# Reordering VectorE's work behind three short projections and around the residual

### What is the reference?

```python
h = rmsnorm(x, norm_mix_g)
z = h @ w_in                       # one projection, its columns split below
a_u, a_v, b_b, b_c, b_x, c_q, c_k, c_v, d_z, gates = split(z)
y_a = gmlp_spatial_gate(a_u, a_v, ...) @ w_a_out         # gelu, layernorm of v, mixing in chunks of 128
y_b = (b_b * causal_short_conv(b_c * b_x, b_conv)) @ w_b_out
y_c = dilated_mixture(c_q, c_k, c_v, rel_bias) @ w_c_out # three window attentions
y_d = multiscale_pool(d_z, d_w, d_scale) @ w_d_out       # trailing means of 2, 4, 8, 16, less d_z
x = x + (sigmoid(gates) * (y_a, y_b, y_c, y_d)).sum() @ w_o
x = x + square(relu(rmsnorm(x, norm_ff_g) @ w_ff1)) @ w_ff2
return rmsnorm(x, final_g)
```

### Which lines change?

The helper `near_scaled`, which emptied both banks of a near unit, did two lows and then scaled the result, is cut in two: `near_out` (one bank) and `near_times` (scaling); the lows are called apart. At Bc the scaling comes straight behind the banks, then the turned copy of head 2, then the scores of head 3. The first bank of Bx is emptied next, with one low (unit Bb.1) between it and the second. `conv_p` follows. Four lows (G3_0.0 to G3_0.3) now stand together behind the turned copy of head 3; before, G3_0.0 was done between the emptied banks of Bc and their scaling. The means of D, before in front of Bx, go behind the gated convolution, and so do the layernorm's last steps and the low of G3_1.0. In the output projection, residual(0) stands behind two lows, not four, and the other lows follow it.

```diff
@@ -1175,16 +1175,15 @@
                     reached(dve, f"PV_{h - 2}")
                 dve.tensor_copy(pt_ring[h % 2], bank(BANK["PT"] + h % 2)).then_inc(pt_ready, 1)
 
-            def near_scaled(dst, i, name, toks):
-                n = toks.stop - toks.start
-                marks_ = parts(name, 2)
-                for blk, mark in enumerate(marks_):
-                    reached(dve, mark)
-                    b = bank(BANK[mark])
-                    link(dve.tensor_copy(near_raw[:, blk, :], b[:, n:2 * n]))
-                    dve.tensor_tensor(near_raw[:, blk, :], near_raw[:, blk, :], b[:, 0:n], ALU.add).then_inc(near_set, 1)
+            def near_out(name, blk):
+                mark = parts(name, 2)[blk]
+                reached(dve, mark)
+                b = bank(BANK[mark])
+                link(dve.tensor_copy(near_raw[:, blk, :], b[:, NEAR:2 * NEAR]))
+                dve.tensor_tensor(near_raw[:, blk, :], near_raw[:, blk, :], b[:, 0:NEAR], ALU.add).then_inc(near_set, 1)
+
+            def near_times(dst, i):
                 dve.wait_ge(near_set, 2 * i + 2)
-                refill(*marks_)
                 apart = lambda ap: ap.rearrange("p a (r i) -> p a r i", r=RES)
                 dve.tensor_tensor(dst[:, :, 0:HALO].rearrange("p a (i r) -> p a r i", r=RES), apart(near_raw[:, :, P:NEAR]),
                                   rs_b[:, OWN - P:OWN].rearrange("p (r i) -> p r i", r=RES)[:, :, STEP - HALO // RES:].unsqueeze(1).to_broadcast([P, 2, RES, HALO // RES]), ALU.mult)
@@ -1210,7 +1209,10 @@
             refill(*parts("A", 4))
             negated(1)
             turned_out(0)
-            near_scaled(d_z, 0, "D", near_cols).then_inc(near_ready, 1)
+            for blk in range(2):
+                near_out("D", blk)
+            refill(*parts("D", 2))
+            near_times(d_z, 0).then_inc(near_ready, 1)
 
             dve.wait_ge(g_sq, 1)
             link(dve.tensor_scalar(gelu_t, gelu_t, GELU_A, 1.0, ALU.mult, ALU.add))
@@ -1226,24 +1228,31 @@
             variance(1, ln_stats[:, 7:8], places[0], 1.0, 4 * EPS)
             dve.wait_ge(mix_in, 16 * MIX_DMAS)
             dve.scalar_tensor_tensor(out=av, in0=av, scalar=ln_stats[:, 6:7], in1=ln_sb[:, 0, :], op0=ALU.subtract, op1=ALU.mult)
-            link(near_scaled(conv_c, 1, "Bc", near_cols))
+            for blk in range(2):
+                near_out("Bc", blk)
+            link(near_times(conv_c, 1))
+            turned_out(2)
             negated(3)
-            turned_out(2)
-            means()
+            near_out("Bx", 0)
+            refill("Bc.0")
+            near_out("Bx", 1)
+            link(near_times(conv_p, 2))
+            dve.tensor_tensor(conv_p, conv_p, conv_c, ALU.mult).then_inc(near_ready, 1)
             dve.wait_ge(m_ready, HEADS)
             dve.tensor_tensor(far_share[:], amax[:], far_own[:, 0, :], ALU.subtract).then_inc(share_in, 1)
-            link(near_scaled(conv_p, 2, "Bx", near_cols))
-            dve.tensor_tensor(conv_p, conv_p, conv_c, ALU.mult).then_inc(near_ready, 1)
             turned_out(3)
-            refill("Bb.0")
+            refill("Bc", "Bx.0", "Bx", "Bb.0")
 
             by_head = lambda ap: ap.unsqueeze(2).to_broadcast([P, HEADS, DH])
             heads = lambda ap: ap.rearrange("p (h d) -> p h d", h=HEADS)
-            refill("Bb")
             dve.wait_ge(conv_ready, 1)
             reached(dve, "BbT")
             own_order = lambda ap: ap.rearrange("p a (r i) -> p a r i", r=RES)
             dve.tensor_tensor(own_order(conv_gated), conv_out.rearrange("p a (i r) -> p a r i", r=RES), own_order(pair("BbT")), ALU.mult).then_inc(conv_set, 1)
+            link(norm_factor(1, places, vcol[:, 3, 1:2]))
+            dve.scalar_tensor_tensor(out=av, in0=av, scalar=vcol[:, 3, 1:2], in1=ln_sb[:, 1, :], op0=ALU.mult, op1=ALU.add).then_inc(v_ready, 1)
+            refill("Bb")
+            means()
             gate_refills = gate_parts(3, 0)
             refill(gate_refills[0])
             dve.wait_ge(p_ready, HEADS)
@@ -1252,8 +1261,6 @@
             link(dve.tensor_tensor(far_own[:, 1, :], far_own[:, 1, :], far_share[:], ALU.mult))
             link(dve.tensor_tensor(den[:], den[:], far_own[:, 1, :], ALU.add))
             link(dve.reciprocal(inv_den[:], den[:]))
-            link(norm_factor(1, places, vcol[:, 3, 1:2]))
-            dve.scalar_tensor_tensor(out=av, in0=av, scalar=vcol[:, 3, 1:2], in1=ln_sb[:, 1, :], op0=ALU.mult, op1=ALU.add).then_inc(v_ready, 1)
             refill(gate_refills[1])
             refill(gate_refills[2])
             refill(gate_refills[3])
@@ -1314,7 +1321,7 @@
             merge_last(1)
             refill("Y1_3")
             merged_low(1)
-            refill(*parts("wo_00", 2), *parts("wo_01", 2))
+            refill(*parts("wo_00", 2))
 
 
             dve.wait_ge(tail_in, 16 * TAIL_DMAS)
@@ -1335,9 +1342,9 @@
                         ins.then_inc(xg_lo, 1)
 
             residual(0)
-            refill(*parts("wo_10", 2))
+            refill(*parts("wo_01", 2))
             residual_low(0)
-            refill("wo_11.0")
+            refill(*parts("wo_10", 2), "wo_11.0")
             residual(1)
             refill("wo_11")
```

### Where does the old version spend its time?

The page is one execution under the profiler, slowest core; times in us unless marked ns, Lnnn a source line. Parts: engine busy times, 40 slices in busy tenths (PEclk is TensorE's granted clock), DMA queues, the critical chain, the costliest instruction groups (busy, mean ns, idle before and its releaser), DMA issues.

```text
span 322.8 us, 4896 instructions; the slowest of 8 cores (319.8 to 322.8 us)
## 1 busy us (share of the span) xinstructions
PE 306.8 (95%) x1826; PEld 260.0 (81%) x1826; DVE 255.6 (79%) x376; ACT 206.7 (64%) x272; POOL 25.0 (8%) x30
## 2 busy tenths in 40 slices
PE   6999989999999999999979999997999999999991
PEld 5788889998998898977968755585788888888981
DVE  1799896467736779686799798869989898998885
ACT  3888472237815977377447645076888878876781
POOL 0000100000000000100040732500000000000002
PEclk9999999999999999999989999999999999999998
DMA  6999984218898988999968997999999999999911
GB/s 154 285 318 256 315 282 169 67 21 261 251 198 265 252 280 271 279 240 276 328 234 261 275 297 213 274 315 304 347 332 330 334 308 332 339 315 326 332 45 65
DMA packets 26834, 83.53 MB, mean 259 GB/s; under 512 B 3483, under 2 KB 6939, under 8 KB 26812
## 3 DMA queue, kind: packets, MB, share of 16 engines
q1 hardware_dynamic: 26668, 83.10, 83.9%
q10 hardware_dynamic: 144, 0.13, 0.1%
HBM read 82.14 MB, written 1.08 MB: 258 GB/s over the span
## 4 chain that ended last, share of the span: by engine, by line
PE 63%; DVE 14%; DMA 10%; SPq 6%; issue 2%; POOL 2%; ACT 2%; DVEq 0%; ACTq 0%
PE banks L511 14%; PE banks L512 14%; PE banks L513 14%; DMA w_raw<-in_w 10%; DVE w_lo L955 6%; PE banks L820 3%; PE banks L505 3%; PE banks L506 3%; PE banks L504 3%; PE banks L868 2%; SPq L372 2%; SPq L360 1%; PE banks L657 1%; PE banks L658 1%; PE banks L659 1%
## 5 line engine op out<-in xcount | busy, mean ns | idle before, releaser
L955 DVE TENSOR_TENSOR w_lo<-w_raw,w_hi 128x1024 fp32r<-128x1024 f32 x104 | 125.7, 1241 | 21.0 <-ACT w_hi L1405 20.4
L1405 ACT ACTIVATE w_hi<-w_raw 128x1024 fp32r<-128x1024 f32 x104 | 108.3, 1059 | 46.2 <-PE banks L513 17.9
L511 PE MATMUL banks<-w_hi,features 128*128 128x512 f32 (+1 forms) x296 | 107.3, 362 | 1.6 <-DVE near_raw L1185 0.8
L512 PE MATMUL banks<-w_lo,features 128*128 128x512 f32 (+1 forms) x296 | 104.1, 352 | 0.0
L513 PE MATMUL banks<-w_hi,features 128*128 128x512 f32 (+1 forms) x296 | 103.8, 351 | 0.0
L511 PEld LDWEIGHTS banks<-w_hi,features 128*128 128x128 f32 x296 | 55.8, 188 | 11.2 <-issue 2.3
L512 PEld LDWEIGHTS banks<-w_lo,features 128*128 128x128 f32 x296 | 55.7, 188 | 7.8 <-issue 1.0
L513 PEld LDWEIGHTS banks<-w_hi,features 128*128 128x128 f32 x296 | 55.6, 188 | 7.8
L504 PE MATMUL banks<-features,w_hi 128*128 128x320 f32 (+2 forms) x80 | 24.4, 305 | 0.0
L505 PE MATMUL banks<-features,w_lo 128*128 128x320 f32 (+2 forms) x80 | 24.3, 304 | 0.0
L506 PE MATMUL banks<-features,w_hi 128*128 128x320 f32 (+2 forms) x80 | 24.2, 303 | 0.0
(11 more groups left out here) (232 smaller groups left out, 433.3 us busy)
## 6 DMA issues: line engine op xcount, KB each, us to landing
w_raw<-in_w SPq DMA_DIRECT2D x109, 512.0 KB, 10.1
w_more<-in_w SPq DMA_DIRECT2D x19, 512.0 KB, 10.8
x_raw<-in_xT SPq DMA_DIRECT2D x7, 512.0 KB, 11.2
tail<-in_w SPq DMA_DIRECT2D x6, 512.0 KB, 11.2
rs_b<-in_w SPq DMA_DIRECT2D x6, 512.0 KB, 11.4
w_raw<-in_w SPq DMA_DIRECT2D x7, 128.0 KB, 9.8
x_raw<-in_xT SPq DMA_DIRECT2D x2, 256.0 KB, 4.7
bias<-dist_scratch_near SPq DMA_DIRECT2D x4, 128.0 KB, 5.9
```

The lines of the kernel that those rows point to most:

```text
L511: pe.matmul(dst, act(0), w_hi[:, s, c], start=first, stop=False)
L512: pe.matmul(dst, act(0), w_lo[:, s, c], start=False, stop=False)
L955: dve.tensor_tensor(w_lo[:, s, :], raw_at(u), w_hi[:, s, :].bitcast(F32), ALU.subtract).then_inc(w_lo_done, 1)
L1405: act.activation(w_hi[:, s, :], raw_at(u), ACT.Copy).then_inc(w_hi_done, 1)
```

### What were the times without the change?

| what | value |
|---|---|
| time before, median of 3 runs | 324.86 us (lowest 324.5) |
| the profiled execution's own time | 324.67 us, span of the slowest core 322.8 us |
| busy share of that span | PE 95%, DVE 79%, ACT 64%, POOL 8% |
| DMA queue q1 | 83.10 MB, 83.9% of 16 engines |
| busy in 162 to 166 us | PE 2.31, DVE 3.86, ACT 2.98 of 4 us; clock 1.00, DMA share 0.98 |
| busy in 166 to 170 us | PE 4.00, DVE 3.90, ACT 0.67 of 4 us; clock 0.57, DMA share 0.23 |
| busy in 190 to 194 us | PE 3.24, DVE 4.00, ACT 2.90 of 4 us; clock 1.00, DMA share 0.88 |
| busy in 194 to 198 us | PE 3.65, DVE 2.91, ACT 1.39 of 4 us; clock 1.00, DMA share 0.38 |
| busy in 218 to 222 us | PE 2.76, DVE 4.00, ACT 2.24 of 4 us; clock 1.00, DMA share 0.98 |
| busy in 222 to 226 us | PE 3.62, DVE 4.00, ACT 2.85 of 4 us; clock 1.00, DMA share 0.99 |

### What happened to the run time?

The edit cost 2.1% of the run time.

The changed kernel takes 330.19 us (median of 6 runs) against 324.29 us for the kernel before in the same runs: a ratio of 1.0206, 95% interval 1.018 to 1.0232. It is slower by about 2%; whether by more or less than 2% the interval leaves open. The predicted 325.5 us (323.0 to 328.0) was too low. One of the six runs of the kernel before took 354.02 us in a slower state; such runs are left out of every ratio, and of the ranges of times given for the experiments.

A forecast was written before the change was run, and what follows sets the result against it. TensorE, busy 95% of the span, sets the end, stopping where the change acts only for VectorE, itself busy without a break. +1.0 us for ya and -0.4 for the residual gave roughly +0.6: 325.5 us, range 323.0 to 328.0.

The forecast's parts named there:

- the wait at the bank of Bx would go: TensorE at Bx: its 0.8 us wait goes, as the bank is emptied ahead of the means.
- the stop for the turned copy of head 1: TensorE's 1.7 us wait ahead of the reordering: it stays, with the low clock behind it.
- VectorE would give nothing back ahead of ya: VectorE's list before ya is as long as before: ya stays within 0.3 us, TensorE only waits longer there.
- the two new waits counted against VectorE: VectorE: about 1 us for Bx.0 and 1.3 us for B's turned gate replace 2.14 us idle before the gated convolution.
- the two moved lows would leave the DMA idle and make unit wo_00.0 late: Loads ahead of ya: DMA idle some 5 us more, unit at 191 to 193 us, ya late by 0.5 to 2 us.
- the stop has no price behind itself: Behind TensorE's wait for ya: the forecast sum holds no term for a lower clock there.
- the residual's new place would win 0.4 us: Output projection: 2.4 us of lows move behind the residual, TensorE wins up to 0.8 us, 0.4 us counted.

### Why was the prediction wrong?

The main cause of the slowdown is the place of two lows, the VectorE halves of the weight units Bb.1 and G3_0.0. Each low frees a raw weight place for the next load. Moved behind other work, they left the DMA idle for about 3.5 us more between 162 and 174 us (on the slowest cores 8.2 us busy before, 4.8 after; 8.8 and 4.4 in the mean). The load of unit wo_00.0, the first of the output projection, landed at 188.4 to 194.1 us, where it had been 186.2 to 189.8. ya, the gated output of the gMLP branch for which TensorE waits, stands behind that unit's low in VectorE's list. TensorE's wait for ya rose from at most 0.8 us to 4.8 to 9.4 us. With these two lows alone put back in the new kernel the ratio was 1.0075 (1.003 to 1.012), against 1.0206 for the whole change, the load landed by 190.4 us on every core and the wait was 2.9 to 3.1 us. With only lows moved in the old kernel (these two and the two of Bx behind them) the ratio was 1.0189 (1.0067 to 1.031), with waits of 5.8 to 7.9 us.

- That the wait at the bank of Bx would go: right, and it brought more than counted. The prediction counted 0.8 us. On seven of eight cores this wait had been 1.5 to 1.6 us, and on six a stretch at a granted clock of 0.50 lay between 166 and 179 us, on one of them behind an earlier stop. Between the scores and the weighted sum of head 3 TensorE went from 15.3 to 11.5 us in the mean of the cores. The sum rested on the slowest core, where the wait was smallest.
- That the stop for the turned copy of head 1, 1.7 us with the low clock behind it, would stay: no core of the changed kernel had it, and that was chance. It stands ahead of the first moved instruction; with the two lows put back it was 1.0 to 1.8 us on three cores. The profiled execution of the changed kernel came to the scores of head 3 1.4 us sooner in the mean of the cores (162.9 us for 164.2) with nothing changed up to there.
- That VectorE would give nothing back ahead of ya, so that TensorE only waits longer there: right. With the two lows put back, the load was in time, and ya came 28.6 us behind the scores of head 3, for 28.4 before, while TensorE waited 3.0 us for it. The way there was not the one told: of the two new waits counted against VectorE, about 1 us and about 1.3 us, 0.15 and 0.63 us were seen on core 5.
- That the two moved lows would leave the DMA idle and make unit wo_00.0 late: right in mechanism, and this is the mis-sized term. It was put at 0.5 to 2 us for ya, 1.0 in the sum, with the unit landing at 191 to 193 us (which with its high and low is 0.4 to 2.4 us by the prediction's own figures). Counted from the scores of head 3, the turned ya came 2.7 us later in the mean of the cores (31.1 us for 28.4), and 5.8 us later on core 5, the slowest after (34.1 us for 28.3). The load was not issued later (177.2 us in the mean for 179.5): nine loads went out in 5 us behind the dry stretch, wo_00.0 last, and it was 13.6 us in flight in the mean for 8.5, and 16.6 us on core 5. Four loads issued behind it are 1.0 to 1.7 us of that, as shown by holding them back. The metric is the slowest core, and the landing time differs by 5.6 us between cores, where it had been 3.6; the spread of their spans grew from 3.0 us (319.8 to 322.8) to 5.8 us (322.7 to 328.5). The term was worked out for one core.
- That the stop has no price behind itself: a step that was left out. Behind the stop of 4.8 to 9.4 us TensorE ran at a granted clock of 0.50, its lower level of 1.2 GHz, on all eight cores; before, the clock was 1.00 behind ya on every core. From ya to the first turned residual the changed kernel took 26.6 us; the old kernel with the same order of the residual took 24.7. That is 1.9 us. The price hardly depends on the length of the stop: with the two lows put back, a stop of 3.0 us, it was 1.6 us. The prediction named the low clock behind an earlier stop of 1.7 us and did not carry it over to the one it forecast. The Trainium skill, in "TensorE: Matmul & The Clock Gate", section "Part 1: The HAM clock gate", has the clock fall to 1.2 GHz when the array has been idle; the traces agree, with 0.50 behind the wait for ya on all eight cores.
- That the residual's new place would win 0.4 us: wrong in sign. Put alone into the old kernel, it brought the first turned residual 1.0 us sooner and made the rest 1.9 us longer (86.9 for 85.0 us), because the second residual now stands behind five lows of 1.2 us where it stood behind three. The ratio was 1.0026 (0.9998 to 1.0054), so in time this loss is not clear of noise.

The forecast of +0.6 us came from +1.0 for ya and -0.4 for the residual. Counted from the scores of head 3, in the mean of the cores: 2.7 us for ya (3.8 won ahead of it, 6.5 lost at it), 1.9 for the clock, -1.0 and +1.9 for the residual make 5.5 us, and 5.4 were measured. Putting the two lows back takes 2.7 of the 5.4 us away; the other 2.7 are the low clock behind the 3.0 us stop that the rest of the new order keeps (1.6), the residual (0.9) and 0.2 at ya. The start that was 1.4 us faster by chance brings the mean span down to 4.1 us more (321.7 to 325.8). Between the slowest cores, core 1 before and core 5 after, the same sum is 5.9 us longer for ya, 0.4 up to the first residual and 1.9 behind it, with 2.5 us won by chance at the start: 5.7 us (322.8 to 328.5), where the medians of the runs differ by 5.9 us.

What stays open: with the lows and the residual both as before, the kernel still ran 1.0092 (1.0066 to 1.0119) times as long. Its 3 us wait for ya and a second stretch of low clock, 0.81 from about 204 to 219 us on core 0, are seen in its trace, and both lie where its profiled execution loses time. Why the clock fell to 0.81, with TensorE busy throughout, no run tells apart.

### What carries over to other kernels?

An instruction that reads a buffer for the last time is also what starts the next load: before moving one, count the loads that wait in order behind it, and find the first result that stands behind their arrival in some engine's list. A gain ahead of an engine that is busy without a break turns into a wait at its next result, and such a stop can also lower TensorE's clock behind it (here on all eight cores, for stops of 2.9 to 3.1 us as for those of 4.8 to 9.4). Where the metric is the slowest core, size such a term by the spread between cores and not by one of them. Compare from the last point up to which nothing was changed, not from the start of the execution.

### What was not expected of the hardware?

- A load issued 3.4 us earlier (177.49 for 180.87 us) landed 4.3 us later (194.06 for 189.80 us): it was the ninth load of 512 KB in 5 us behind a dry stretch, and four more were issued before it had landed. With the loads behind it held back until it had landed, it was 11.9 us in flight in the mean of the cores for 13.6, so loads that are issued behind one still slow it. The Trainium skill says in "DMA: Bandwidth & Descriptors", section "Queues, rings and completion order", that completion is not first in, first out per issuing engine. The thirteen loads issued here from 172.5 to 186.0 us on core 5 landed in the order of their issue, which does not bear it out and does not speak against it.
- A third clock beside 0.50 and 1.00: 0.81, from about 200 us to the end on all eight cores in the kernel with lows and residual as before (in each of its six runs at least six cores had a mean clock of 0.91 to 0.92, while the kernel before, run in the same rounds, had 0.98 to 1.00 in 15 of its 17 runs). In the same kernel on another chip it lasted some 15 us (0.81 to 0.83 from 204 to 218 us on core 0). The kernel with the new order and only the residual undone had 0.81 at 212 to 224 us too (core 0). In the profiled executions of the kernel before and of the changed kernel the clock is 1.00 on all cores from 205 to 230 us. The new order alone does not explain it: on the second chip cores 6 and 7 of both these kernels also ran at 0.81 from about 19 to 28 us, where nothing was changed. The Trainium skill has a limiter at 13/16 of the clock once three cores of a die run dense matmuls ("TensorE: Matmul & The Clock Gate", section "Part 1: The HAM clock gate"). The level agrees (0.81); the condition doesn't, as the kernel before keeps all eight cores 95% busy at 0.99.
